# Dropping 16 leading positions from five projections of a second layer

### Which function is being tuned?

```python
def mixer_block(x, pos, attend, conv_prev, h_prev, p, l):
    hn = rmsnorm(x, p['ln_mix'][l])
    z = hn @ p['w_in'][l]
    q, k, v, xr, yr, ga, gr = jnp.split(z, offs, axis=-1)
    att, k_state, v_state = attend(l, q, k, v, p['attn_sinks'][l])
    rec, h_last, conv_state = rglru_branch(xr, conv_prev, h_prev, pos, ...)
    rec = rec * jax.nn.gelu(yr)
    merged = jax.nn.sigmoid(ga) * (att @ p['w_att_proj'][l]) + jax.nn.sigmoid(gr) * (rec @ p['w_rec_proj'][l])
    return x + merged @ p['w_out'][l], k_state, v_state, conv_state, h_last
...
# run_trunk: mixer, then a dense SwiGLU (layer 0) or a top-2-of-8 expert SwiGLU (layer 1), then rmsnorm
y_prompt = y_p[:, N_META:]          # the 16 meta positions are not returned
```

### Which lines change?

In layer 1 alone, the merge gates, `yr`, the attention projection, the recurrent projection and the output projection, and the elementwise work on their inputs and results, are computed for columns 16 to 335 in place of 0 to 335. Keys, values, queries, the recurrent input, the recurrent gates, the scan, the router and the experts keep all 336. For the first 16 positions `x` keeps the value that layer 0 left, and the router and the experts go on to read it. The number of instructions stays the same.

```diff
+        def kept(l):
+            return slice(META if l else 0, T)
...
-                    pool.tensor_tensor(attl[:, k, :], qkx[:, k, :], atth[:, k, :].bitcast(F32), ALU.subtract).then_inc(att_lo, 1)
+                    pool.tensor_tensor(attl[:, k, kept(l)], qkx[:, k, kept(l)], atth[:, k, kept(l)].bitcast(F32), ALU.subtract).then_inc(att_lo, 1)
...
-                    pool.tensor_tensor(rect[:, t, 0:TP], hs[:, t, 0:TP], yr[:, t, 0:TP], ALU.mult)
+                    pool.tensor_tensor(rect[:, t, first:TP], hs[:, t, first:TP], yr[:, t, first:TP], ALU.mult)
...
-                    v.tensor_copy(yr[:, t, :], ps[t % 2][:, 0:T]).then_inc(z_evac, 1)
+                    v.tensor_copy(yr[:, t, kept(l)], ps[t % 2][:, kept(l)]).then_inc(z_evac, 1)
...
-                        chunk(c0 + C_I + s, ps[s % 2][:, 0:T], xnh, xnl)
+                        tokens = kept(l) if s >= 2 else slice(0, T)
+                        chunk(c0 + C_I + s, ps[s % 2][:, tokens], xnh[:, :, tokens], xnl[:, :, tokens])
...
-                    chunk(c0 + C_Y + m, ps[m % 2][:, 0:T], xnh, xnl)
+                    chunk(c0 + C_Y + m, ps[m % 2][:, kept(l)], xnh[:, :, kept(l)], xnl[:, :, kept(l)])
...
-                    chunk(c0 + C_A + m, ps[m % 2][:, 0:T], atth, attl, ready=None if m else att_lo, count=KD * l)
+                    chunk(c0 + C_A + m, ps[m % 2][:, kept(l)], atth[:, :, kept(l)], attl[:, :, kept(l)], ready=None if m else att_lo, count=KD * l)
...
-                    ins = three(ps[m % 2][:, 0:T], whi[c % 2][:, n % 8, :], wlo[c % 2][:, n % 8, :], rech[:, k, :],
-                                recl[:, k, :], k == 0, k == KR - 1)
+                    ins = three(ps[m % 2][:, kept(l)], whi[c % 2][:, n % 8, :], wlo[c % 2][:, n % 8, :], rech[:, k, kept(l)],
+                                recl[:, k, kept(l)], k == 0, k == KR - 1)
...
-                    chunk(c0 + C_O + m, ps[m % 2][:, 0:T], mgh, mgl, ready=None if m else mg_split, count=KD * l)
+                    chunk(c0 + C_O + m, ps[m % 2][:, kept(l)], mgh[:, :, kept(l)], mgl[:, :, kept(l)], ready=None if m else mg_split, count=KD * l)
```

More of the change, by code:

```diff
@@ L440, in _ @@
                     pool.wait_ge(att_hi, 2 * l + k // 4 + 1)
-                    pool.tensor_tensor(attl[:, k, :], qkx[:, k, :], atth[:, k, :].bitcast(F32), ALU.subtract).then_inc(att_lo, 1)
+                    pool.tensor_tensor(attl[:, k, kept(l)], qkx[:, k, kept(l)], atth[:, k, kept(l)].bitcast(F32), ALU.subtract).then_inc(att_lo, 1)
+                first = kept(l).start
                 for t in range(KR):
@@ L654, in _ @@
                         act.wait_ge(pe_chunk, c + 1)
-                        dst = gates[:, s - 3, :] if s >= 3 else qkx[:, 5 + s, :]
-                        copy(dst, ps[c % 2][:, 0:T]).then_inc(z_evac, 1)
+                        if s >= 3:
+                            copy(gates[:, s - 3, kept(l)], ps[c % 2][:, kept(l)]).then_inc(z_evac, 1)
+                        else:
+                            copy(qkx[:, 5 + s, :], ps[c % 2][:, 0:T]).then_inc(z_evac, 1)
                     if s + 1 < NU:
@@ L663, in _ @@
                     c = c0 + C_G + j
-                    nc.scalar.activation(gates[:, 2 * j:2 * j + 2, :], gates[:, 2 * j:2 * j + 2, :], ACT.Sigmoid).then_inc(gates_ready, 1)
+                    nc.scalar.activation(gates[:, 2 * j:2 * j + 2, kept(l)], gates[:, 2 * j:2 * j + 2, kept(l)], ACT.Sigmoid).then_inc(gates_ready, 1)
                     act.wait_ge(pe_chunk, c + 1)
@@ L692, in _ @@
                         half = slice(0, 4) if t == 1 else slice(4, KD)
-                        copy(atth[:, half, :], qkx[:, half, :]).then_inc(att_hi, 1)
+                        copy(atth[:, half, kept(l)], qkx[:, half, kept(l)]).then_inc(att_hi, 1)
                     if t == K1:
@@ L701, in rec_high @@
                     act.wait_ge(rec_ready, KR * l + t + 1)
-                    copy(rech[:, t, :], rect[:, t, :]).then_inc(rec_hi, 1)
+                    copy(rech[:, t, kept(l)], rect[:, t, kept(l)]).then_inc(rec_hi, 1)
                 for j in range(N_A):
@@ L713, in _ @@
                         half = slice(5 * (j - 1), 5 * j)
-                        nc.scalar.activation(yr[:, half, :], yr[:, half, :], ACT.Gelu_apprx_tanh).then_inc(yr_ready, 1)
+                        nc.scalar.activation(yr[:, half, kept(l)], yr[:, half, kept(l)], ACT.Gelu_apprx_tanh).then_inc(yr_ready, 1)
                     for t in REC_STEPS.get(j - 1, ()):
@@ L1112, in rec_low @@
                     ve.wait_ge(rec_hi, KR * l + t + 1)
-                    v.tensor_tensor(recl[:, t, :], rect[:, t, :], f32(rech[:, t, :]), ALU.subtract).then_inc(rec_split, 1)
+                    v.tensor_tensor(recl[:, t, kept(l)], rect[:, t, kept(l)], f32(rech[:, t, kept(l)]), ALU.subtract).then_inc(rec_split, 1)
                 for j in range(N_A):
@@ L1120, in _ @@
                         ve.wait_ge(gates_ready, KD * (l + 1))
-                    v.tensor_tensor(gates[:, j, :], ps[j % 2][:, 0:T], gates[:, j, :], ALU.mult).then_inc(ap_post, 1)
+                    v.tensor_tensor(gates[:, j, kept(l)], ps[j % 2][:, kept(l)], gates[:, j, kept(l)], ALU.mult).then_inc(ap_post, 1)
                     lo(c + 2)
@@ L1139, in _ @@
                         ve.wait_ge(pe_chunk, c + 1)
-                        ins = v.tensor_tensor(gates[:, KD + m, :], ps[m % 2][:, 0:T], gates[:, KD + m, :], ALU.mult)
+                        ins = v.tensor_tensor(gates[:, KD + m, kept(l)], ps[m % 2][:, kept(l)], gates[:, KD + m, kept(l)], ALU.mult)
                         ins.then_inc(rp_post, 1)
                         ve.wait_ge(rp_post, KD * l + m + 1)
-                        step(v.tensor_tensor(gates[:, m, :], gates[:, m, :], gates[:, KD + m, :], ALU.add))
+                        step(v.tensor_tensor(gates[:, m, kept(l)], gates[:, m, kept(l)], gates[:, KD + m, kept(l)], ALU.add))
                     lo(c + 2)
                     if done:
-                        step(v.tensor_copy(mgh[:, m, :], gates[:, m, :]))
-                        v.tensor_tensor(mgl[:, m, :], gates[:, m, :], f32(mgh[:, m, :]), ALU.subtract).then_inc(mg_split, 1)
+                        step(v.tensor_copy(mgh[:, m, kept(l)], gates[:, m, kept(l)]))
+                        v.tensor_tensor(mgl[:, m, kept(l)], gates[:, m, kept(l)], f32(mgh[:, m, kept(l)]), ALU.subtract).then_inc(mg_split, 1)
                         m += 1
@@ L1153, in _ @@
                     ve.wait_ge(pe_chunk, c + 1)
-                    v.tensor_tensor(x[:, m, :], ps[m % 2][:, 0:T], x[:, m, :], ALU.add).then_inc(x_added, 1)
+                    v.tensor_tensor(x[:, m, kept(l)], ps[m % 2][:, kept(l)], x[:, m, kept(l)], ALU.add).then_inc(x_added, 1)
                     if m < KD - 1:
```

### What does the profiler show before the change?

The page is one execution under the profiler, slowest core; times in us unless marked ns, Lnnn a source line. Parts: engine busy times, 40 slices in busy tenths (PEclk is TensorE's granted clock), DMA queues, the critical chain, the costliest instruction groups (busy, mean ns, idle before and its releaser), DMA issues.

```text
span 1443.1 us, 24031 instructions
## 1 busy us (share of the span) xinstructions
PE 1390.0 (96%) x8252; PEld 1268.8 (88%) x8252; DVE 1086.1 (75%) x1597; ACT 830.5 (58%) x1224; POOL 157.9 (11%) x175
## 2 busy tenths in 40 slices
PE   6999999899999999999999998998999999999996
PEld 6988899899999999999888998986888888888884
DVE  5678776967666664465787669665999999989996
ACT  4355557734433333343555576255888888888883
POOL 2000002401000000001000025021120121021000
PEclk9999999999999999999999999998999999999998
DMA  6443335344544444444432444477999999999991
GB/s 236 132 138 92 94 116 150 118 147 141 176 139 142 144 145 143 140 140 146 124 100 88 130 133 125 145 289 260 384 397 386 403 373 372 400 377 374 388 327 53
DMA packets 83688, 299.86 MB, mean 208 GB/s; under 512 B 9616, under 2 KB 10896, under 8 KB 83600
## 3 DMA queue, kind: packets, MB, share of 16 engines
q1 hardware_dynamic: 78192, 279.96, 55.7%
q0 software_dynamic: 5408, 18.72, 4.2%
HBM read 287.07 MB, written 11.58 MB: 207 GB/s over the span
## 4 chain that ended last, share of the span: by engine, by line
PE 79%; DVE 12%; issue 4%; ACT 3%; DMA 1%; POOL 0%; DVEq 0%; ACTq 0%; POOLq 0%
PE ps L1392 17%; PE ps L1394 17%; PE ps L1393 17%; PE ps L1683 7%; PE ps L1687 7%; PE ps L1684 7%; DVE mwlo L945 3%; DVE wlo L880 3%; ACT whi L531 1%; PE ps L1491 1%; PE ps L1507 1%; DVE hs L1093 1%; ACT mwhi L531 1%; PE ps L1467 1%; PE ps L1516 1%
## 5 line engine op out<-in xcount | busy, mean ns | idle before, releaser
L880 DVE TENSOR_TENSOR wlo<-raw,whi 128x1024 fp32r<-128x1024 f32 x232 | 288.5, 1244 | 185.3 <-ACT whi L531 184.6
L531 ACT ACTIVATE whi<-raw 128x1024 fp32r<-128x1024 f32 x216 | 228.5, 1058 | 336.3 <-PE ps L1394 332.9
L945 DVE TENSOR_TENSOR mwlo<-mraw,mwhi 128x1024 fp32r<-128x1024 f32 x293 | 348.7, 1222 | 37.4 <-ACT mwhi L531 32.7
L531 ACT ACTIVATE mwhi<-mraw 128x1024 fp32r<-128x1024 f32 x293 | 307.3, 1060 | 62.1 <-PE ps L1687 61.6
L1392 PE MATMUL ps<-xuh,whi 128*128 128x336 f32 x576 | 184.6, 320 | 11.9 <-DVE xul L892 7.5
L1393 PE MATMUL ps<-xul,whi 128*128 128x336 f32 x576 | 182.7, 317 | 0.0
L1394 PE MATMUL ps<-xuh,wlo 128*128 128x336 f32 x576 | 182.5, 317 | 0.0
L1392 PE MATMUL ps<-xnh,whi 128*128 128x336 f32 x544 | 176.7, 325 | 4.8 <-DVE wlo L880 4.0
L1394 PE MATMUL ps<-xnh,wlo 128*128 128x336 f32 x544 | 172.4, 317 | 0.0
L1393 PE MATMUL ps<-xnl,whi 128*128 128x336 f32 x544 | 172.1, 316 | 0.0
L1683 PE MATMUL ps<-mwhi,xeh 128*128 128x512 f32 x384 | 153.2, 399 | 0.0
(11 more groups left out here) (308 smaller groups left out, 2672.9 us busy)
## 6 DMA issues: line engine op xcount, KB each, us to landing
mraw<-w_moe SPq DMA_DIRECT2D x295, 512.0 KB, 8.1
raw<-w_mix SPq DMA_DIRECT2D x160, 512.0 KB, 3.6
raw<-w_ffn SPq DMA_DIRECT2D x72, 512.0 KB, 3.6
x<-x_in SPq DMA_DIRECT2D x4, 336.0 KB, 5.0
tok_d<-xt POOLq DMA_DIRECT2D x6, 224.0 KB, 5.1
ysum_d<-zero POOLq DMA_DIRECT2D x3, 448.0 KB, 10.5
ysum<-ysum_d POOLq DMA_DIRECT2D x3, 448.0 KB, 10.0
o_y<-nt SPq DMA_DIRECT2D x8, 168.0 KB, 1.9
```

Of the source, the lines that this page charges most:

```text
L531: return nc.scalar.activation(out, in_, ACT.Copy)
L880: v.tensor_tensor(wlo[c % SPLIT][:, :, :], raw[:, c % RING, :].rearrange("p (k n) -> p k n", n=P), f32(whi[c % SPLIT][:, :, :]), ALU.subtr ...
L945: v.tensor_tensor(mwlo[q % MRING][:, :, :], mraw[q % MRING][:, :].rearrange("p (k n) -> p k n", n=512), f32(mwhi[q % MSPLIT][:, :, :]), AL ...
```

### What were the times without the change?

| what | value |
|---|---|
| time before, median of 3 | 1448.24 us (1447.2 to 1449.54) |
| the profiled execution's own time | 1444.89 us |
| its span | 1443.1 us |
| PE busy | 1390.0 us, 96% of the span |
| DVE busy | 1086.1 us, 75% |
| ACT busy | 830.5 us, 58% |
| POOL busy | 157.9 us, 11% |
| mean ns of one matmul, 336 columns (L1393, `xnl`) | 316 |
| mean ns of one matmul, 512 columns (L1684, `xeh`) | 390 |

### Did it help?

The edit saved 0.5% of the run time.

The changed kernel takes 1441.82 us (median of 5, 1440.72 to 1442.94) against 1449.54 us for the kernel before beside it: ratio 0.995, with a 95% interval of 0.9935 to 0.9965. It is 7.7 us faster; the interval spans 5.1 to 9.4 us. Against the 15 later runs of the kernel before (median 1448.37 us) it is 6.5 us.

What follows compares the result with a forecast made beforehand. TensorE was taken to bound the changed stages, save the recurrent branch's and attention projections. Savings of 5.7 and 1.4 us, summing to 7.1 us, went with a forecast of 1441.1 us, range 1438.6 to 1444.0.

Steps and rivals of the forecast that it cites:

- The prediction's sum: Saving over the changed layer 1 stages: 5.7 us in full plus 1.4 us in part, together 7.1 us.
- 7 ns a matmul: In layer 1's shortened projections, 16 columns less save 7 ns on each of 1248 matmuls, 8.7 us at most.
- The whole gain in gates, recurrent and output projection: 5.7 us: In these 34 chunks of layer 1, 816 matmuls give their whole saving, 5.7 us.
- The rival that the softmax pieces set the time of the gate chunks: Gate chunks go by the softmax pieces between them and give nothing, leaving 1444 us; called less far off, no separate chance.
- Half a gain, 1.4 us, in the recurrent branch's projection and the attention projection: There 432 matmuls, worth 3.0 us, run partly behind VectorE and ScalarE, whose weight splits do not shrink; 1.4 us counted.
- Shorter work on the other engines: Slightly shorter copies and products on VectorE and ScalarE, counted within the 1.4 us, with no size of their own.
- The gain is kept through the experts: Experts keep TensorE at 99.69 of 100 us, so their earlier start is kept to the end.
- A second round of experts: Changed router values push one expert past 128 slots: some 400 us more, about 1850 us; held very unlikely.

### Why was the prediction right?

The main cause: the 1248 matmuls of five projections stream 16 columns less, and in the merge gates, the recurrent projection and the output projection TensorE is what everything waits for. With only the matmuls shortened, and all copies, sigmoids and splits at full width, the kernel took 1441.89 us against 1448.37 us, 6.5 us less; the whole change measured 1441.82 us, 7.7 us less than the runs beside it (interval 5.1 to 9.4) and 6.5 us less than the same 1448.37 us. With 32 columns left out the kernel took 1435.37 us, 13.0 us less. The prediction's sum was 5.7 and 1.4 us, 7.1 us; the two parts measured one at a time saved 5.88 and 1.26 us in their traces, 7.14 us.

- **7 ns a matmul.** Right on the whole, but not one price for all. The prediction took 6.7 to 7.3 ns for 16 columns, from a chunk's period and from the durations of 336 and 512 columns. In the last nine chunks of the recurrent projection, starts of 336, 320 and 304 columns lie on average 153.2, 146.9 and 139.6 ns apart: 6.8 ns per 16 columns, or 0.42 ns a column. In the merge gates (16 chunks, without the distance after each first matmul) they lie 154.6, 146.4 and 138.6 ns apart: 8.0 ns per 16 columns, or 0.50 ns a column. Why a column costs more there stays open. The period divided by the columns (0.46 ns) happens to lie between the two. The Trainium skill ("TensorE: Matmul & The Clock Gate", section "Wait — 56ns, not 53.3ns?") has the distance of starts as columns by 2.4 GHz and about 2.5 ns more: that slope agrees with the recurrent projection and not with the gates, and what comes on top is larger here, 12 to 15 ns.
- **The whole gain in gates, recurrent and output projection: 5.7 us.** Right. With only these at 320 columns the kernel took 1443.41 us, 5.0 us less, and its trace saved 5.9 us: gates 3.1, recurrent projection 1.6, output projection 1.2. That is 7.4 ns for each of the 792 matmuls between the first copy of a gate and the last sum into `x`. The rival that the softmax pieces set the time of the gate chunks, so that these give nothing, falls: the distances of starts within the 16 chunks add up to 58.57 us before and 55.56 us after, so most of the 3.1 us lies in these matmuls, and TensorE waited for nothing there in either trace.
- **Half a gain, 1.4 us, in the recurrent branch's projection and the attention projection.** Right in size by the trace, though the timed runs alone don't tell it from nothing: with these two alone at 320 columns the kernel took 1447.79 us, 0.6 us less (interval from 2.3 us less to 0.3 us more), and its trace saved 1.0 us in the first and 0.3 us in the second. At 6.7 ns each their 432 matmuls would be worth 2.9 us. The remainder turned into waiting: TensorE idled 6.2 us in place of 4.4 us for low parts of weights, which VectorE makes between scans and splits that did not shrink.
- **Shorter work on the other engines.** The prediction counted it in with the 1.4 us. It is small: the trace of the change and that of the matmuls alone agree within 0.05 us in every changed stage but the attention projection, where both lost time to the clock.
- **The gain is kept through the experts.** Right. From the last sum into `x` to the last product of the experts' gate and up stage with the high parts of weights and rows it is 426.6 us before (978.00 to 1404.6) and 426.4 us after (973.11 to 1399.5).
- **A second round of experts.** It did not come: the expert stage has the same length.
- **Not foreseen: TensorE's clock.** In the profiled run of the change, TensorE dropped to the lower of its two levels (1.2 in place of 2.4 GHz) after idling 2.09 us in the attention projection. Twelve distances of starts were 267 ns in place of 147 ns, 1.4 us; the stage took 32.71 us, against 31.62 us in the run where only it and the recurrent branch's projection were shortened and the clock stayed up. So in this profile the steps from the gates to the output projection saved 6.1 us and not the 7.1 us of the two parts. Two more differences of this one execution hide part of the rest: it reached the gates 1.2 us later (718.40 against 717.18 us), ahead of any changed work, and its last expert products stayed longer at 1.2 GHz, so that the end came 39.9 us after that last product, and not 38.5 us (mean granted clock of this stretch 0.83 against 0.89). With them 6.1 us become the 3.7 us between the two profiled spans, while the medians of the timed runs stand 7.7 us apart. The profiled execution of the kernel before was a quick one: its 1444.89 us lie under every timed run of that kernel (1446.88 us and more).

### What carries over to other kernels?

Leaving out columns pays by the distance of starts that a column adds (0.42 ns in one stage here, 0.50 ns in another), not by a matmul's duration, and in full only in stages where TensorE has no gap. Count the stages one by one: the same cut of 5% was worth 5.9 us on 816 matmuls that ran without a gap, and 1.3 us on 432 that wait for another engine's split weights. Part of what a faster TensorE saves there comes back as idling. After such idling its clock sometimes fell, which cost 1.1 and 1.4 us in the two stages where this was measured.

### What did the runs show of the hardware?

After nearly the same wait in the attention projection (2.1 to 2.3 us) TensorE's clock fell in two of six profiles (before, the change and four variants of it), and stayed up in four. In two of these kernels (all matmuls shortened, and only those of the recurrent branch and the attention projection), the wait before the same chunk was 2.27 us in both, and the waits of the stage were 6.2 us in both; the clock fell in the first and not in the second. The same stage of layer 0 runs the same work in all six kernels. There too the longest wait was 2.1 us in each, and the clock fell after it in two profiles (granted clock 0.50 from 290 to 292 us) and stayed up in four. So the length of the wait alone does not decide it, and the fall needs no change of the kernel; what decides it isn't settled here. The Trainium skill ("TensorE: Matmul & The Clock Gate", section "What's actually happening") says that the number of slow matmuls at a kernel's start varies from run to run for one and the same kernel; what is seen here lies in the middle of a kernel, and varies likewise.

The scatter of the timed runs goes with the clock: of the 15 runs of the kernel before, the four with a mean granted clock of 0.991 or more took 1446.88 to 1447.45 us, and the eleven at 0.990 or less 1447.6 to 1449.96 us. No run tests which of the two follows from the other.

At the lower clock the distance of starts is the columns by 1.2 GHz with nothing added: 267 ns at 320 columns (894.05 to 894.32 us in the change's timeline), where at the full clock 13 to 14 ns come on top of 133 ns (146.4 ns in the gates, 146.9 ns in the recurrent projection).
